# Half of a small projection moved behind the out projection, norm factors as columns, and branch products on GpSimd

### What does this kernel compute?

```python
mix = (gate_a * ya + gate_b * yb) @ w_out          # 2048 -> 2048
h = h + rmsnorm(mix, g_mix_post)
u = rmsnorm(h, g_ffn_pre)
up = causal_depthwise_conv(u @ w_up, conv_w, conv_b)   # 2048 -> 11264
gate_ff, value = jnp.split(up, [D_FF], axis=-1)
f = (jax.nn.gelu(gate_ff, approximate=True) * value) @ w_down   # 5632 -> 2048
h = h + rmsnorm(f, g_ffn_post)
e = p @ w_ple_in                                    # 256 -> 2048
h = h + jax.nn.sigmoid(h @ w_ple_gate) * e
```

### Which lines change?

The stage `ple` is cut in two. Four of its column groups become a stage of their own, `ple_a`, behind the out projection; ScalarE copies their results to `eT[:, 0:8]`, stores them to DRAM (1 MB), and SyncE loads them back into `eT` among the first weight pieces of the gate. The input `p` is split into its two parts once more for that, before the stage `rest`. The sums and the spreading of norm 1 stand inside `ple_a`, in place of six matmuls into a bank that nobody reads. Norm 3 now goes by columns as norm 1 does, and its sums and spreading stand inside the rest of `ple`. The spread factors are copied from PSUM to `rstd` by ScalarE. Of the branch, VectorE multiplies only the first quarter of the tiles by the factors, in halves; GpSimd multiplies the other three in place, and VectorE adds them to the residual.

```diff
@@ -183,7 +183,7 @@
         eps, one = small_c[:, 0:1], small_c[:, 1:2]
-        COLUMNS = (1, 6)
+        COLUMNS, APART = (1, 3, 6), (1, 6)
...
@@ -344,7 +347,9 @@
         st_down = Stage("down", quad("w_down", FT), 2, f_x, lambda j: (f_ready, 2 * j + 2), "act")
-        st_ple = Stage("ple", quad("w_ple_in", 2), 2, p_x, main_x(SPLIT["ple_in"]), "act")
+        st_ple_a = Stage("ple_a", quad("w_ple_in", 2), 1, p_x, main_x(SPLIT["ple_a"]), "act")
+        st_ple = Stage("ple", [cols("w_ple_in", 2, 0, 0, (4 + k) * G) for k in range(4)], 1, p_x,
+                       main_x(SPLIT["ple_in"]), "act")
         st_gate = Stage("ple_gate", pair("w_ple_gate"), 4, act_x, main_x(SPLIT["ple_gate"]), "act")
...
@@ -367,7 +372,6 @@
         st_out.left_first = st_down2.left_first = 1
-        st_ple.written_out, st_ple.late = 2, {g + 3: [(g // 4, g % 4)] for g in range(5)}
         st_gate.crossed, st_gate.spare, st_gate.written_out, st_gate.hi_first = ACROSS, ps_t, 2, 16
@@ -509,6 +513,10 @@
                             sp.dma_start(tab[:, 0:ONES_AT], a["tables"][:, 0:ONES_AT]).then_inc(tab_landed, 16)
+                        if st is st_gate and first and at == 2:
+                            sp.wait_ge(e_kept, 16)
+                            sp.wait_ge(piece_used, st_ple.piece0)
+                            sp.dma_start(eT[:, 0:8, :].rearrange("p k t -> p (k t)"), e_dram).then_inc(e_landed, 16)
                         if st is st_mix and at == 0:
@@ -628,7 +636,10 @@
                         if k == 1:
-                            pe.wait_ge(left_squared, COLUMNS.index(n) + 1)
+                            if n in APART:
+                                pe.wait_ge(left_squared, APART.index(n) + 1)
+                            else:
+                                pe.wait_ge(sq_ready, 8 * pooled(n) + 8)
                         if k == 2:
@@ -793,13 +804,12 @@
             stream(st_out)
-            sum_squares(1)
-            idle(1)
-            spread_columns(1)
-            idle(5)
+            stream(st_ple_a, lambda piece: sum_squares(1) if piece == 0 else None,
+                   lambda piece: spread_columns(1) if piece == 0 else None)
             stream(st_up, sums_beside(2))
             stream(st_down)
-            stream(st_ple, lambda piece: sum_squares(3) if piece == 0 else None)
+            stream(st_ple, lambda piece: sum_squares(3) if piece == 0 else None,
+                   lambda piece: spread_columns(3) if piece == 0 else None)
             stream(st_gate)
@@ -846,10 +856,10 @@
-            def copy_to(st, dst, norm=None):
+            def copy_to(st, dst, norm=None, pair0=0):
                 def ep(i, s):
                     whole(st, i, s)
-                    pair = i * len(st.slots) + s
+                    pair = i * len(st.slots) + s + pair0
                     ps = bank_of(st, i, s)[:, :].rearrange("p (c t) -> p c t", c=2)
...
@@ -887,7 +897,12 @@
                 elif n:
-                    act.wait_ge(piece_used, (st_down if n == 3 else st).piece0)
+                    act.wait_ge(piece_used, (st_down if n == 3 else st_ple_a).piece0)
+                if gain is None and c == 0:
+                    for t in (0, 2):
+                        act.wait_ge(resid_ready, 8 + t // 2 + 1)
+                        act.activation(act_hi[:, t:t + 2, :], hT[:, t:t + 2, :], ACT.Copy).then_inc(x_hi_ready, 1)
+                    return
                 if gain is None:
@@ -897,6 +912,11 @@
                         last.then_inc(x_hi_ready, 1)
+            def keep_factors(n):
+                act.wait_ge(spread, COLUMNS.index(n) + 1)
+                act.activation(rstd[:, :], ps_n[:, TOK:], ACT.Copy).then_inc(factors_kept, 1)
@@ -1060,7 +1080,7 @@
             act.preload_act_table(ACT.Sqrt)
-            ahead(st_up, range(3))
+            ahead(st_ple_a, range(3))
             end = st_out.bodies - 1
@@ -1070,14 +1090,28 @@
             act.activation(mT[:, 15, :], ps_t[1][:, TOK:], ACT.Copy).then_inc(evacuated["act"], 1)
+            ahead(st_ple_a, (3,))
+            ahead(st_up, (0,))
             root(1)
+            ple_a_copy = copy_to(st_ple_a, eT)
+            ple_a_copy(0, 0)
+            keep_factors(1)
+            ahead(st_up, (1,))
+            ple_a_copy(0, 1)
+            round_up(2, 0)
+            ahead(st_up, (2,))
+            ple_a_copy(0, 2)
             ahead(st_up, (3,))
-            round_up(2, 0)
+            ple_a_copy(0, 3)
+            act.wait_ge(evacuated["act"], st_ple_a.evac0 + 4)
+            act.dma_start(e_dram, eT[:, 0:8, :].rearrange("p k t -> p (k t)")).then_inc(e_kept, 16)
             round_up(2, 1)
...
                     round_up(2, (piece - 1) // 2)
+                if piece == 7:
+                    act.wait_ge(e_kept, 16)
                 if piece in (7, 8):
@@ -1109,17 +1143,20 @@
             act.preload_act_table(ACT.Sqrt)
-            ple_copy = copy_to(st_ple, eT)
-            stream(st_ple, ple_copy, lambda piece: root(3) if piece == 4 else None, last, 2)
-            ple_copy(1, 1)
+            ple_copy = copy_to(st_ple, eT, None, 4)
+            stream(st_ple, None, None, last, 2)
             ahead(st_gate, (0,))
+            root(3)
+            ple_copy(0, 0)
+            keep_factors(3)
+            ahead(st_gate, (1,))
+            ple_copy(0, 1)
             round_up(3, 0)
-            ahead(st_gate, (1,))
-            ple_copy(1, 2)
             ahead(st_gate, (2,))
-            ple_copy(1, 3)
+            ple_copy(0, 2)
+            ahead(st_gate, (3,))
+            ple_copy(0, 3)
             round_up(3, 1)
-            ahead(st_gate, (3,))
@@ -1219,11 +1256,14 @@
-            def root(n):
+            def root(n, between=None):
                 dve.wait_ge(std_ready, n + 1)
...
                     dve.reciprocal(col, col).then_inc(factors_ready, 1)
-                    dve.wait_ge(spread, COLUMNS.index(n) + 1)
+                    if between:
+                        between()
+                    else:
+                        dve.wait_ge(spread, COLUMNS.index(n) + 1)
                     return
@@ -1262,8 +1302,14 @@
+                if c:
+                    x = slice(4 * c, 4 * c + 4)
+                    dve.wait_ge(normalized, 6 * n + 2 * c)
+                    dve.tensor_tensor(hT[:, x, :], hT[:, x, :], src[:, x, :], ALU.add).then_inc(resid_ready, 2)
+                    return
                 k = 4 // parts
-                over = (rstd[:, :] if n else ps_n[:, TOK:]).unsqueeze(1).to_broadcast([P, k, TOK])
+                over = rstd[:, :].unsqueeze(1).to_broadcast([P, k, TOK])
+                dve.wait_ge(factors_kept, n + 1)
                 for at in range(0, 4, k):
...
@@ -1705,16 +1753,20 @@
             split(proj1[:, QB:QB + 4, :], y_hi[:, 4:8, :], y_lo[:, 4:8, :]).then_inc(split_ready, 1)
+            dve.wait_ge(p_landed, 16)
+            split(pT[:, :, :], p_hi[:, :, :], p_lo[:, :, :]).then_inc(split_ready, 1)
             last = stream(st_rest, scaled_to(st_rest, proj1, QB // 2 + 18), None, last)
...
             stream(st_out, None, lambda piece: gated_low(7, True) if piece == 2 else None, last, 0)
-            ahead(st_up, range(3))
-            root(1)
+            stream(st_ple_a)
+            root(1, lambda: ahead(st_up, (0,)))
             normed(mT, 0, 0, 2)
             round_off(2, 0)
+            ahead(st_up, (1,))
             normed(mT, 0, 1)
+            ahead(st_up, (2,))
+            round_off(2, 1)
             ahead(st_up, (3,))
-            round_off(2, 1)
             normed(mT, 0, 2)
@@ -1760,16 +1812,11 @@
-            def beside_ple(piece):
-                if piece == 4:
-                    root(3)
-                if piece == 6:
-                    fed(0)
-            stream(st_ple, None, beside_ple)
+            stream(st_ple)
+            root(3, lambda: ahead(st_gate, (0,)))
+            normed(m2T, 1, 0, 2)
             for k in range(2):
                 dve.wait_ge(rot_kept[k], 16 * (STATE_TILES // 2))
-            ahead(st_gate, (0,))
             round_off(3, 0)
@@ -1902,7 +1949,18 @@
             add_squares(0)
+            def normalize(n, src):
+                pool.wait_ge(factors_kept, n + 1)
+                pool.drain()
+                over = rstd[:, :].unsqueeze(1).to_broadcast([P, 2, TOK])
+                for pair in range(2, 8):
+                    x = src[:, 2 * pair:2 * pair + 2, :]
+                    pool.tensor_tensor(x, x, over, ALU.mult).then_inc(normalized, 1)
             add_gained(1, mT, "g_mix_post", st_out)
+            normalize(0, mT)
             def turned(j):
@@ -1910,6 +1968,7 @@
             add_gained(3, m2T, "g_ffn_post", st_down, turned)
+            normalize(1, m2T)
             add_squares(4, lambda j: pool.memset(cz[:, :, :, :], 0.0).then_inc(cz_zero, 1) if j == 6 else None)
```

(11 more changed lines are left out.)

### What does the profiler show before the change?

One profiled execution on the slowest core, in us unless ns is written; L12 is line 12 of the kernel. 1 busy time (PEld: TensorE's weight loads), 2 busy tenths in 40 slices (PEclk: granted clock), 3 DMA queues, 4 the chain that ended last, 5 costly groups with the idle time before them and its releaser, 6 DMA issues.

```text
span 2631.7 us, 57285 instructions
## 1 busy us (share of the span) xinstructions
PE 2620.1 (100%) x22824; PEld 2610.2 (99%) x22824; DVE 1805.5 (69%) x2266; ACT 1220.2 (46%) x1476; POOL 239.7 (9%) x181
## 2 busy tenths in 40 slices
PE   9999999999999999999999999999999999999998
PEld 9999999999999999999999999999999999999998
DVE  6555555757888888886577899777677777665444
ACT  5334555445444444444455455554544444444443
POOL 2000000031000000015921122100100000000000
PEclk9999999999999999999999999999999999999999
DMA  7665555565655555677866766556666666666664
GB/s 265 193 199 175 156 162 180 177 212 160 201 191 191 191 191 191 204 245 237 243 199 193 230 199 184 174 181 204 187 198 191 191 191 192 193 194 195 195 195 147
DMA packets 154693, 513.08 MB, mean 195 GB/s; under 512 B 23344, under 2 KB 30128, under 8 KB 154416
## 3 DMA queue, kind: packets, MB, share of 16 engines
q1 hardware_dynamic: 149488, 500.82, 60.8%
q10 hardware_dynamic: 5056, 10.16, 1.1%
HBM read 498.86 MB, written 10.49 MB: 194 GB/s over the span
## 4 chain that ended last, share of the span: by engine, by line
PE 96%; DVE 2%; DVEq 1%; ACT 1%; issue 0%; ACTq 0%
PE bank L526 79%; PE ps_t L526 12%; PE ps_a L526 2%; PE ps_n L526 1%; PE ps_o L526 1%; DVE w_lo L1201 1%; DVE pr L1564 0%; ACT w_hi L828 0%; DVEq L1554 0%; PE ps_t L772 0%; DVE hT L1837 0%; DVE pr L1549 0%; DVEq L1271 0%; PE ps_t L691 0%; DVEq L1551 0%
## 5 line engine op out<-in xcount | busy, mean ns | idle before, releaser
L1201 DVE TENSOR_TENSOR w_lo<-w_raw,w_hi 128x1024 fp32r<-128x1024 f32 x928 | 1147.3, 1250 | 678.3 <-ACT w_hi L828 675.7
L828 ACT ACTIVATE w_hi<-w_raw 128x1024 fp32r<-128x1024 f32 x928 | 974.9, 1056 | 1150.2 <-PE bank L526 887.1
L526 PE MATMUL bank<-act_hi,w_hi 128*128 128x256 f32 x4560 | 1065.5, 277 | 0.0
L526 PE MATMUL bank<-act_lo,w_hi 128*128 128x256 f32 x4560 | 1065.5, 277 | 0.0
L526 PEld LDWEIGHTS bank<-act_lo,w_hi 128*128 128x128 f32 x4560 | 856.3, 188 | 0.0
L526 PEld LDWEIGHTS bank<-act_hi,w_hi 128*128 128x128 f32 x4560 | 856.0, 188 | 0.0
L526 PE MATMUL bank<-act_hi,w_lo 128*128 128x256 f32 x4560 | 622.6, 279 | 0.0
L526 PEld LDWEIGHTS bank<-act_hi,w_lo 128*128 128x128 f32 x4560 | 564.0, 188 | 1.0
L526 PE MATMUL bank<-f_lo,w_hi 128*128 128x256 f32 x1364 | 319.4, 276 | 0.0
L526 PE MATMUL bank<-f_hi,w_hi 128*128 128x256 f32 x1364 | 319.4, 276 | 0.0
L526 PEld LDWEIGHTS bank<-f_lo,w_hi 128*128 128x128 f32 x1364 | 256.2, 188 | 0.0
(11 more groups left out here) (266 smaller groups left out, 1994.5 us busy)
## 6 DMA issues: line engine op xcount, KB each, us to landing
w_raw<-in_w_up SPq DMA_DIRECT2D x352, 512.0 KB, 4.1
w_raw<-in_w_in SPq DMA_DIRECT2D x252, 512.0 KB, 3.7
w_raw<-in_w_down SPq DMA_DIRECT2D x176, 512.0 KB, 4.4
w_raw<-in_w_out SPq DMA_DIRECT2D x64, 512.0 KB, 3.8
w_raw<-in_w_ple_gate SPq DMA_DIRECT2D x32, 512.0 KB, 4.4
w_raw<-in_w_branch_attn SPq DMA_DIRECT2D x16, 512.0 KB, 3.9
rot_kept<-rot_new ACTq DMA_DIRECT2D x16, 384.0 KB, 5.2
rot<-rot_kept SPq DMA_DIRECT2D x16, 384.0 KB, 4.5
```

Source lines behind the costliest of these rows:

```text
L526: return pe.matmul(o, l, r, start=start, stop=stop, skip_group_check=True)
L828: act.activation(w_hi[:, k, 0:n, :], w_raw[:, k, 0:n, :], ACT.Copy).then_inc(hi_ready, 1)
L1201: dve.tensor_tensor(w_lo[:, k, 0:n, :], w_raw[:, k, 0:n, :], w_hi[:, k, 0:n, :].bitcast(F32), ALU.subtract).then_inc(lo_ready, 1)
```

### How long did it take before?

| | before |
|---|---|
| median of 3 runs | 2634.24 us (2633.75 to 2634.34) |
| profiled execution, its time | 2633.48 us |
| its span in the trace | 2631.7 us |
| TensorE (PE) busy | 2620.1 us, 100% of the span |
| VectorE (DVE) busy | 1805.5 us, 69% |
| ScalarE (ACT) busy | 1220.2 us, 46% |
| GpSimd (POOL) busy | 239.7 us, 9% |
| DMA | 513.08 MB, mean 195 GB/s |

### Faster or slower?

Run time stayed within half a per cent, up by 0.33%.

The changed kernel takes 2643.15 us (median of 7 runs, 2641.61 to 2643.44) against 2633.82 us for the kernel before (2633.43 to 2635.0). The ratio is 1.0033, with a 95% interval of 1.0024 to 1.0043: slower by 9.3 us. The profiled execution took 2643.27 us, its span is 2641.3 us.

A forecast was written before the change was run, and what follows sets the result against it. TensorE, busy for 100% of the span, was taken to set the time; the two stretches around norms would shrink from 21.02 to about 16.6 us, a gain of 4.4 us, giving 2629.8 us, range 2627.6 to 2632.2.

The forecast's parts named there:

- a start of 8.2 to 8.6 us at the up projection: Behind the out projection: effective up start after 8.2 to 8.6 us, with a longer chain, a late bank, GpSimd beside VectorE.
- 8.0 to 8.5 us at the gate: Behind the down projection: column sums, spreading and halves keep the gate from starting before about 8.0 to 8.5 us.
- the sum without the overlap: Two stretches around the norms: 6.66 + 14.36 = 21.02 us before, about 16.6 us expected after.
- the term of the overlap: Up projection's start: GpSimd works beside VectorE, named among the reasons for 8.2 to 8.6 us, without its own size.
- VectorE's first product: Behind the out projection, which ends at 610.58: the longer chain makes it slip from 613.38 to about 614.9.
- the chain on VectorE: Behind the out projection: lengthened by 1.36 us of first piece, an up piece's rounding, a factor copy of about 0.39 us.
- The case in which the prediction saw it end slower: Store and reload, about 5.4 us each, hold up weight pieces; GpSimd slowing VectorE leaves no gain: about 2640.6 us, chance 0.06.
- the 4.4 us of gain: Both stretches around the norms together: 21.02 us falls to about 16.6, a gain of 4.4 us, or 0.17%.

### Why was the prediction wrong?

- **The main cause.** The change made three quarters of the branch products on GpSimd while VectorE stood on the path to the next projection, and each engine held the other up. VectorE's operations on 128x512 with two inputs in SBUF took 1.60 to 1.79 us instead of 0.69 us, and the up projection began 16.27 us behind the out projection instead of 6.66 (effective start: as if its matmuls had run at full pace from there). With only those products given back to VectorE the kernel took 2634.20 us, not 2643.15; the kernel before with only six such products added beside the first norm went from 2633.75 to 2640.26 us.
- **The step that failed.** The prediction named GpSimd beside VectorE as one reason for a start of 8.2 to 8.6 us at the up projection and 8.0 to 8.5 us at the gate, and gave it no price of its own. With nobody making those products the stretches measured 8.23 and 8.63 us and the kernel 2629.66 us, where 2629.8 us had been forecast. So the sum without the overlap came out, and the term of the overlap was mis-sized: it is (16.27 - 8.23) + (13.56 - 8.63) = 12.97 us by the traces, 13.5 us by the medians. That the rest agrees so closely is partly luck: in that run VectorE's first product came 616.22 - 611.41 = 4.81 us behind the out projection, where the prediction had 614.9 - 610.58 = 4.3, and yet TensorE waited for only 0.28 us there, so the chain on VectorE, which the prediction made the limit, did not set the start.
- **The case in which the prediction saw it end slower named the right agent and priced the wrong one.** It put 10.8 us on the store and reload of 1 MB and said that GpSimd would eat the gain, for 2640.6 us; but its sum still takes off the 4.4 us of gain, so GpSimd has no price in it either. The DRAM traffic was still there in the kernel of 2629.66 us, so it cannot have cost much; by itself it was not taken out.
- **A part of the loss is TensorE's clock.** With the grown waits on VectorE TensorE's clock fell: it was granted at 0.50 and 0.52 (1.2 GHz) in two stretches of 3 us at the up projection, with matmuls 0.21 us apart instead of 0.113. Filling the waits with matmuls that nobody reads, nine at the up projection and four at the gate, kept it at 1.00 and brought back 2.6 us (2640.59 us against 2643.15), by the trace all of it at the up projection, where 16.27 became 14.12 us. This part hangs on the first: with VectorE's own products the clock stayed at 1.00 from 611 to 640 us, though the change had dropped the six matmuls into an unread bank there too; and in the kernel before with GpSimd's products added, which still has the six, it was 0.53 from 623 to 626 us.
- **Offloading VectorE was no gain even per product.** Six products of 128x1024 cost 4.5 us of the kernel's time on VectorE and 13.5 us as twelve halves on GpSimd. VectorE's own 4.5 us were not free either. The traces give a reason, which no run tested alone: the small pieces fill the ring's four buffers, so VectorE has split one up piece ahead of the norm's products where it had split three before, and the others come behind them; with its products it leads the chain from 620.92 us on.
- **A stated rule that the traces bear out.** The Trainium skill, "SBUF — State Buffer", section "Who interferes with whom", says that a VectorE instruction with two SBUF inputs contends with a GpSimd instruction that reads SBUF, and one with at most one SBUF input, outside VectorE's 2-port modes, does not. The traces agree: 1.57 us for a sum of two SBUF tiles against 0.68 us for a product with its factors in PSUM, both under the same GpSimd products, in the kernel before with those added. The change also moved those factors from PSUM to SBUF for norm 1, which made VectorE's products there open to the same hold.

### What carries over to other kernels?

Before moving elementwise work to GpSimd, look at what VectorE does in the same microseconds: if it is on the path there with two-input operations in SBUF, the move costs more than it takes off, and starting GpSimd some microseconds later only moves the loss. Price such a move by a run in which nobody does the moved work, and by one in which its first owner does: here the first gained 4.3 us, the second nothing (2634.20 against 2633.75 us), and GpSimd lost 9.3 us, so the place of that work decided the sign.

### What did the runs show of the hardware?

- VectorE and GpSimd held each other. GpSimd's 128x512 products took 1.45 to 1.76 us each at norm 1, against about 1.3 us for three begun at the gate while VectorE was idle, in the run in which GpSimd started later; VectorE's 128x512 operations took 1.60 to 1.79 us instead of 0.69, and its low parts of 128x256 took 1.48 to 1.52 us instead of 0.47.
- The two went by turns: from 616.27 to 624.44 us GpSimd's products began 1.4 to 1.7 us apart, with one operation of VectorE begun between each two. Neither got ahead, and a pair took less than the two alone (0.69 and about 1.3 us).
- A VectorE product with one input in PSUM kept its 0.68 us in the middle of GpSimd's work.
- With TensorE's two waits (2.15 and 2.60 us) the granted clock fell, in the second of them: it was 0.84 from 623 to 626 us, 0.50 and 0.52 in the next two stretches of 3 us, and 1.00 again from 632 us; TensorE was busy all the time from 629 to 632 us, and its matmuls still stood 0.21 us apart there. That loss comes on top of the waits.
